# The first mixer's six projections as seven products of half-size blocks each

## The chip, the core and the metric

The kernel runs on one core of a Trainium2 chip. Its engines work side by side, each through its own list of instructions, and they meet only at semaphores. TensorE (PE in the profile, its weight loads are PEld) multiplies, VectorE (DVE) and ScalarE (ACT) do elementwise work and empty the accumulation banks, GpSimd (POOL) does elementwise work and starts DMAs, SyncE (SP) starts the DMAs that bring the weights. The metric is the device time of one execution in microseconds (us).

## What is computed

The reference is a trunk of two layers. Each layer is a mixer (two kinds of attention side by side) and a mixture of experts. All tensors are float32, with 512 tokens of width 1024. Cut to the part that the change touches:

```python
hn = rmsnorm(h, attn_norm[layer])                       # (1, 512, 1024)
zq, zk, zv, zf, dq, dk, dv = split_cols(hn @ w_in, EVEN_SPLIT)
log_f = log_sigmoid(zf + b_f)                           # 8 forget logits per token
o_a = forgetting_attention(heads(zq), heads(zk), heads(zv), log_f)
o_b = dilated_attention(heads(dq), heads(dk), heads(dv), dil_slopes)
h = h + from_heads(concat(o_a, o_b)) @ w_out
h = h + hierarchical_moe(rmsnorm(h, ffn_norm[layer]), ...)
```

`zq, zk, zv, dq, dk, dv` are six projections, each a product of `hn` (512 x 1024) with a 1024 x 512 tile of `w_in`. After the mixer come the router and 32 experts, of which each token uses two.

## The kernel before

The kernel is written engine by engine, in five blocks. What an engine does and in which order is the order of the code in its block. Semaphores with written-out counts say when it may go on. No planner moves anything.

The normed rows are transposed on TensorE (`transpose_normed`, L826) into `hnT`, which holds 1024 features as 8 blocks of 128 partitions by 512 tokens. ScalarE copies blocks 0 to 3 of each 128-token chunk out of the bank, VectorE blocks 4 to 7 (both functions are called `norm_out`). The four chunks of `x` come through SP's queue, before anything else.

The six weight tiles lie in four buffers `W0` to `W3`. Tiles 0, 1, 2 are the query, key and value of the dilated attention (DIL), tiles 3, 4, 5 those of the forgetting attention (FOX). Tiles 4 and 5 come into `W0` and `W1` when tiles 0 and 1 are used up. For queries and keys `project_features` (L856) makes four groups of 128 features by 512 tokens. Each group sums 8 matmuls of 128 x 128 weights with 512 moving columns in bank 6 or 7, and ScalarE and VectorE empty the group in halves (`features_out`). For values `project_rows` (L868) makes four groups of 128 tokens by 512 features in the same way, emptied by `rows_out`. A float32 matmul shows as two instructions in the profile, so one tile is 64 of them. `s_pj` counts finished groups, `s_pjA` and `s_pjV` the copies.

TensorE's order is: the four transposes, tile 0, eight small matmuls for the forget logits (L1205), tile 1, the first group of tile 2, the scores of the first two DIL heads (`first_scores`, L887), the rest of tile 2, `attention(DIL)`, tiles 3 and 4, the first group of tile 5, two heads' scores, the rest of tile 5, `attention(FOX)`, `mixer_out(0)`, the experts. Score banks are 0 to 2. VectorE frees each of them by its masking pass (L1580).

After tile 0's copies VectorE goes through the forget logits: a chain of small instructions on 8 partitions (L1926 to L1943), part of it with ScalarE (L1457 to L1460). GpSimd stores the result to memory (L765) and loads it back as rows of `Q` and `K` when all DIL scores are done.

SP's queue holds the loads of later stages in a written order: three of the seven first down tiles of the experts (into `D0`, `D1`, `D4`) once tile 0 is done, the gate and up tiles of the experts as the `W` buffers come free, 8 MB of zeros to the buffer of expert results, and then, in `before_routing`, the mixer's output weights as soon as all FOX scores are done (L439).

Of the kernel before, what the change touches and what calls it, by code (L numbers as in the profile page):

```python
# [91 lines left out]
def trunk(nc, x, attn_norm, ffn_norm, final_norm, e_w_in, e_b_f, e_w_out, o_w_in, o_q_norm, o_kv_norm,  # L92
# [87 lines left out]
    with ctx:  # L180
# [72 lines left out]
        zf = [D[3][0:8, 512 * i:512 * i + 512] for i in range(4)]  # L253
        zf_part = [PT[0:8, 0:512], PT[0:8, 512:1024], D[2][0:8, 64:576]]
# [21 lines left out]
        first_bank = (3, 1)  # L276
# [43 lines left out]
        s_heads = sem("head_constants_loaded")  # L320
# [18 lines left out]
        s_pjV = sem("proj_out_dve")  # L339
        s_aug = sem("position_rows")  # L340
# [58 lines left out]
        s_kzero = sem("zeros_made")  # L399
# [30 lines left out]
        def _(sp):  # L430
            for c in range(C):
                sp.dma_start(h[:, c, :], x[0, 128 * c:128 * c + 128, :]).then_inc(s_x[c], 16)
# [121 lines left out]
            for half in range(2):  # L554
                sp.dma_start(W[0][:, :].rearrange("p (k n) -> p k n", k=KD)[:, :, 256 * half:256 * half + 256],
                             ewin_v[:, :, DIL0 + 256 * half:DIL0 + 256 * half + 256])\
                  .then_inc((s_half, s_ld["W0"])[half], (16, 48)[half])
# [25 lines left out]
            sp.wait_ge(s_pj, 8)  # L583
            load_cols("W1", w_tile(1), ewin_v, EVEN_COLS[5], 512)
            sp.wait_ge(s_pj, 12)
            load_gate_up(0, 0)
            sp.wait_ge(s_pj, 16)
            load_gate_up(0, 1)
            sp.wait_ge(s_kzero, 1)
            for lay in range(2):  # L590
                zero_expert_rows(lay)
            sp.wait_ge(s_cst, 32)
            load_down(0, 2)
            sp.wait_ge(s_pj, 20)
            load_gate_up(0, 2)
            sp.wait_ge(s_pj, 24)
# [28 lines left out]
            sp.wait_ge(s_pj, 30)  # L625
            load_gate_up(1, 0)
            sp.wait_ge(s_pj, 34)
            load_gate_up(1, 1)
            sp.wait_ge(s_pj, 44)
            load_gate_up(1, 2)  # L630
            sp.wait_ge(s_pj, 52)
# [14 lines left out]
        def _(pool):  # L646
# [14 lines left out]
            def load_gain(v):  # L661
# [5 lines left out]
                           ).then_inc(s_heads, 16)  # L667
            pool.dma_start(bf_sb[:, :], e_b_f.rearrange("a n -> n a")).then_inc(s_heads, 16)
# [86 lines left out]


            pool.dma_start(zf_w, ewin_v[:, :, ZF0:ZF0 + H]).then_inc(s_small, 16)
            nc.gpsimd.memset(K[64:128, :, :], 0.0).then_inc(s_kzero, 1)
            pool.wait_ge(s_kzero, 1)
            pool.wait_ge(s_nt, 8)  # L760
            alibi_rows(H)
# [40 lines left out]
        def _(pe):  # L802
# [396 lines left out]
            for c in range(C):  # L1199
                transpose_normed(c)  # L1200
# [833 lines left out]
```

## Time and profile before

| | us |
|---|---|
| median of 3 runs | 1081.38 |
| lowest, highest | 1079.98, 1083.04 |
| the profiled execution: device time | 1083.63 |
| the profiled execution: span from first to last instruction | 1081.5 |
| TensorE busy in the span | 996.5 |
| VectorE, ScalarE, GpSimd busy | 389.3, 230.5, 91.2 |

The profile is of one execution. Its times start at the first instruction, and the device time has 2.1 us outside the span. A row of the timeline gives start, duration, engine, line, operation, output and inputs; in brackets stand the idle time ahead of it and what ended that. The duration of a single matmul row includes its way through the array, so the rate of matmuls is read from the distance of their starts. PEclk is the granted TensorE clock, 1.00 for 2.4 GHz and 0.50 for 1.2 GHz.

### The profile page before, as it was taken

Reading aid. Unit: us, or ns where it says so; the run is one execution under the profiler, and the core shown is the slowest. Engines: PE = TensorE matmul, PEld = TensorE weight load, DVE = VectorE, ACT = ScalarE, POOL = GpSimd, SP = SyncE. Lnnn points to the kernel's source line nnn. Section 1 sums busy time; section 2 is a strip of 40 time slices with the busy share of each in tenths; the row PEclk is TensorE's granted clock in tenths of the full one; section 3 lists DMA queues with packets and bytes.
Section 4 is the critical chain, followed back from the end, with each engine's and each line's share of the span. In section 5 each row is a group of like instructions: output and inputs, shape, how many; then the busy total and the mean of one; then the engine's idle time right before and its main releaser. Section 6 shows DMA issues by size and latency. Waiting matters only on the chain.

```text
span 1081.5 us, 12870 instructions
## 1 busy us (share of the span) xinstructions
PE 996.5 (92%) x5140; PEld 576.3 (53%) x5140; DVE 389.3 (36%) x1106; ACT 230.5 (21%) x576; POOL 91.2 (8%) x102
## 2 busy tenths in 40 slices
PE   5999999999998899997879999989999999998976
PEld 3444644455455566665434647536455666665642
DVE  3213811354155332222234317448126333222215
ACT  3212710254011000000022226437112000000002
POOL 2000000001001111111101001000100011111100
PEclk9999999999999999999999999999999999999999
DMA  9640208956228999999999220024634899999996
GB/s 323 227 158 15 78 1 218 232 212 236 101 78 300 415 421 419 419 419 418 419 363 346 111 78 1 11 78 161 235 122 173 310 420 419 421 419 420 418 385 245
DMA packets 64125, 276.95 MB, mean 256 GB/s; under 512 B 12851, under 2 KB 17443, under 8 KB 39994
## 3 DMA queue, kind: packets, MB, share of 16 engines
q1 hardware_dynamic: 53808, 257.48, 61.8%
q0 software_dynamic: 10256, 18.64, 4.9%
q8 instruction: 41, 0.67, 0.3%
q14 instruction: 20, 0.16, 0.0%
HBM read 261.94 MB, written 30.44 MB: 270 GB/s over the span
## 4 chain that ended last, share of the span: by engine, by line
PE 66%; DMA 19%; DVE 6%; issue 4%; SPq 3%; POOL 1%; ACT 1%; POOLq 0%; DVEq 0%
PE bank L856 13%; PE bank L947 10%; PE bank L868 9%; PE bank L1070 9%; DMA K<-rows,small 8%; PE bank L887 6%; PE bank L1084 5%; DMA D<-in_moe_w_down 4%; PE bank L901 3%; DMA hnT<-in_moe_w_down 3%; PE bank L917 2%; PE bank L1264 2%; SPq L455 2%; DMA expert_rows<-K,small 1%; PE bank L981 1%
## 5 line engine op out<-in xcount | busy, mean ns | idle before, releaser
L856 PE MATMUL bank<-hnT,W 128*128 128x512 f32 x336 | 145.1, 593 | 0.8 <-ACT hnT L1358 0.8
L1084 PE MATMUL bank<-D,PT 128*64 128x512 f32 x416 | 103.8, 603 | 10.4 <-DMA D<-in_moe_w_down 10.0
L856 PEld LDWEIGHTS bank<-hnT,W 128*128 128x128 f32 x336 | 63.5, 190 | 80.5 <-issue 79.5
L1070 PE MATMUL bank<-W,PT 128*64 128x256 f32 x640 | 78.3, 385 | 10.3 <-DMA W<-in_moe_w_up 4.1
L1786 DVE SCALAR_TENSOR_TENSOR PT<-bank,small,PT 128x256 f32<-128x256 f32 x32 | 15.5, 484 | 200.9 <-PE bank L1070 200.9
L1808 DVE SCALAR_TENSOR_TENSOR K<-K,small,bank 128x512 f32<-128x512 f32 x64 | 47.8, 747 | 95.4 <-PE bank L1084 95.2
L1070 PE MATMUL bank<-W,cst 128*64 128x256 f32 x640 | 77.9, 383 | 1.5 <-DMA W<-in_moe_w_up 1.5
L1390 ACT ACTIVATE P<-P,nm 128x128 f32<-128x128 f32 (+5 forms) x128 | 68.4, 537 | 30.0 <-DVE nm L1580 29.5
L887 PE MATMUL bank<-K,Q 128*128 128x256 f32 (+3 forms) x256 | 70.4, 416 | 2.2 <-DVE nm L1580 1.0
L868 PE MATMUL bank<-W,hnT 128*128 128x512 f32 (+2 forms) x256 | 71.8, 440 | 0.0
L1430 ACT ACTIVATE PT<-bank 128x256 f32<-128x256 f32 x32 | 12.3, 384 | 268.9 <-PE bank L1076 268.9
L1070 PEld LDWEIGHTS bank<-W,PT 128*64 128x64 f32 x640 | 51.8, 137 | 29.5 <-issue 11.1
L1084 PEld LDWEIGHTS bank<-D,PT 128*64 128x64 f32 x416 | 36.6, 139 | 56.3 <-issue 47.4
L1070 PEld LDWEIGHTS bank<-W,cst 128*64 128x64 f32 x640 | 54.2, 139 | 18.0 <-DMA W<-in_moe_w_up 2.4
L694 POOL DMA_INDIRECT expert_rows<-K,small x30 | 30.3, 1009 | 346.5 <-DVE K L1808 320.4
L947 PE MATMUL bank<-K,oT 128*128 128x512 f32 x128 | 58.7, 599 | 0.0
L868 PEld LDWEIGHTS bank<-W,hnT 128*128 128x128 f32 x256 | 40.4, 190 | 31.1 <-issue 31.1
L947 PE MATMUL bank<-Q,oT 128*128 128x512 f32 x128 | 55.4, 594 | 1.7 <-ACT oT L1406 1.7
L1580 DVE CUSTOM_DVE_ANT_0 P<-bank,cst 128x128 f32<-128x128 f32 (+1 forms) x96 | 46.1, 489 | 27.4 <-PE bank L887 26.1
L1059 PEld LDWEIGHTS bank<-cst,K 128*128 128x128 f32 x256 | 30.9, 193 | 42.8 <-DMA K<-rows,small 35.6
L1059 PE MATMUL bank<-cst,K 128*128 128x128 f32 x256 | 37.0, 288 | 17.5 <-DMA K<-rows,small 17.4
L887 PEld LDWEIGHTS bank<-K,Q 128*128 128x128 f32 x256 | 41.1, 190 | 16.8 <-DVE nm L1580 5.4
(245 smaller groups left out, 1356.1 us busy)
## 6 DMA issues: line engine op xcount, KB each, us to landing
D<-in_moe_w_down SPq DMA_DIRECT2D x48, 1024.0 KB, 21.4
W<-in_moe_w_gate SPq DMA_DIRECT2D x40, 1024.0 KB
W<-in_moe_w_up SPq DMA_DIRECT2D x36, 1024.0 KB, 20.8
hnT<-in_moe_w_down SPq DMA_DIRECT2D x12, 1024.0 KB, 19.2
W<-in_e_w_in SPq DMA_DIRECT2D x5, 2048.0 KB
expert_rows<-K SPq DMA_DIRECT2D x2, 4096.0 KB, 34.6
V<-in_moe_w_gate SPq DMA_DIRECT2D x6, 1024.0 KB
Q<-in_moe_w_gate SPq DMA_DIRECT2D x6, 1024.0 KB
```

The lines of the kernel that those rows point to most:

```text
L694: pool.indirect_dma_start(out=rows[lay], out_offset=bass.IndirectOffsetOnAxis(ap=idx_col, axis=0), in_=src, in_offset=None, bounds_check=l ...
L856: last = nc.tensor.matmul(b[:, :], w[:, k, 128 * fb:128 * fb + 128], hnT[:, k, :], start=(k == 0), stop=(k == KD - 1))
L868: last = nc.tensor.matmul(b[:, at:at + width], hnT[:, k, 128 * c:128 * c + 128], w[:, k, c0:c0 + width], start=(k == 0), stop=(k == KD - 1))
L887: nc.tensor.matmul(bank[b % 3][:, 0:n], Q[:, u, 128 * i:128 * i + 128], K[:, kv, k0:k0 + n], start=True, stop=True).then_inc(s_qk, 1)
L901: last = nc.tensor.transpose(bank[pt_bank[j]][:, 128 * a:128 * a + 128], P[:, u % 2, at:at + 128], ident)
L947: last = nc.tensor.matmul(bank[g % 2][:, :], oT[:, c, k, :], w_out[half][:, k, :], start=(k == 0), stop=(k == KD - 1))
L1059: last = nc.tensor.transpose(bank[half][:, 128 * k:128 * k + 128], src.rearrange("p (x k) -> p k x", k=KD)[:, 4 * half + k, :], ident)
L1070: last = nc.tensor.matmul(bank[b][at, 0:256], XT[k // 4][:, k % 4, at], w[:, 256 * k:256 * k + 256], start=(k == 0), stop=(k == KD - 1))
L1084: last = nc.tensor.matmul(bank[5 + half][at, :], hT[:, 128 * c + 64 * a:128 * c + 64 * a + 64], d[:, col:col + 512], start=(c == 0), stop= ...
L1390: nc.scalar.activation(blk, blk, ACT.Exp, bias=nm[:, b % 8:b % 8 + 1], scale=-1.0, accum_out=den[:, b % 8:b % 8 + 1]).then_inc(s_exp, 1)
L1580: nc.vector.tensor_tensor_reduce(out=P[:, u % 2, p_col(f, i):p_col(f, i) + n], in0=bank[b % 3][:, 0:n], in1=cst[:, at + width - n:at + wid ...
L1808: nc.vector.scalar_tensor_tensor(rows[:, at], rows[:, at], own[:, p:p + 1], bank[5 + half][:, :], ALU.mult, ALU.add).then_inc(s_ye, 1)
```

## The change

Each tile's product is made in quarters. `hnT` is cut into B11, B12 (features 0 to 511, tokens 0 to 255 and 256 to 511) and B21, B22 (features 512 to 1023). A weight tile is cut in the same manner into a11, a12 (output columns 0 to 255, input features in two halves) and a21, a22 (output columns 256 to 511). Four sums of weight quarters, S1 to S4, and four of row quarters, T1 to T4, give seven products in place of eight:

- the order of the products is a11 B11, a12 B21, S1 T1, S2 T2 (on top of the first), a22 T4, S3 T3 (on top of the fourth), S4 B22 (on top of the third);
- each product is 2 x 4 matmuls of 128 x 128 weights with 256 moving columns; they use banks 6, 3, 7, 6, 4, 6, 7;
- ScalarE copies out four partial results (`parts_out`), VectorE makes the four output quarters from them and the banks (`quarter_sum`);
- the T sums are made once by VectorE (`sum_rows`), the S sums of tile 0 by GpSimd and those of tiles 1 to 5 by VectorE (`sum_weights`), each four instructions of 128 x 1024. Two sets of S buffers lie in `D0`, `D1` and in the half of `oT` that only FOX attention writes; T lies in `D3`, `D4`; S3 replaces a21 in place.

Around that, the first half of W0 is loaded ahead of `x` chunks 2 and 3, and the first product of tile 0 stands between the transposes of chunks 1 and 2. The scratch of the forget logits moves to `oT` and `P`. The zeros are written after tile 1 rather than after tile 3. The downs of experts 0, 1 and 6 (loaded after tile 0 before) and 2 (loaded behind the zeros before) come after tile 5. Counts on semaphores follow.

```diff
@@ sync
             for c in range(C):
+                if c == 2:
+                    load_first_half(0)
                 sp.dma_start(h[:, c, :], x[0, 128 * c:128 * c + 128, :]).then_inc(s_x[c], 16)
...
-            sp.wait_ge(s_pj, 4)
+            sp.wait_ge(s_pj, 7)
             load_cols("W0", w_tile(0), ewin_v, EVEN_COLS[4], 512)
-            for e in (0, 1, 6):
-                load_down(0, e)
...
+            sp.wait_ge(s_pj, 42)
+            for e in (0, 1, 2, 6):
+                load_down(0, e)
             load_gate_up(0, 3)
@@ gpsimd
+            def sum_weights(n):
+                pool.wait_ge(*landed(f"W{n % 4}", ("even", n)))
...
+                nc.gpsimd.tensor_tensor(s1, a21, a22, ALU.add).then_inc(s_wsum, 1)
+                pool.wait_ge(s_wsum, 4 * n + 1)
+                nc.gpsimd.tensor_tensor(s2, s1, a11, ALU.subtract).then_inc(s_wsum, 1)
+                nc.gpsimd.tensor_tensor(a21, a11, a21, ALU.subtract).then_inc(s_wsum, 1)
+                pool.wait_ge(s_wsum, 4 * n + 2)
+                nc.gpsimd.tensor_tensor(s4, a12, s2, ALU.subtract).then_inc(s_wsum, 1)
@@ tensor
+            def quarter_products_rest(n, product):
...
+                if n:
+                    pe.wait_ge(s_pjV, before)
+                pe.wait_ge(s_xsum, 1)
+                pe.wait_ge(s_wsum, before + 1)
+                product(bank_t, s1, T1, True)
+                pe.wait_ge(s_pjA, before + 1)
+                pe.wait_ge(s_xsum, 2)
+                pe.wait_ge(s_wsum, before + 2)
+                product(bank_r, s2, T2, False)
+                pe.wait_ge(s_xsum, 3)
+                product(bank_s, a22, T4, True)
...
+            transpose_normed(0)
+            transpose_normed(1)
+            quarter_product = quarter_products(0, False, first_rows, next_rows)
+            transpose_normed(3)
+            quarter_products_rest(0, quarter_product)
@@ vector
+            sum_rows()
+            quarters_out(0, -0.125, Q)
...
             nc.vector.tensor_scalar(zf[3], zf[2], -1.0, None, ALU.mult).then_inc(s_zfv, 1)
-            features_out(K, 1.0, H)
             dve.wait_ge(s_masks, 16)
-            first_probs(DIL)
-            rows_out()
+            sum_weights(1)
+            quarters_out(1, 1.0, K)
+            sum_weights(2)
+            quarters_out(2, 1.0, V, DIL)
             attention(DIL)
...
+            sum_weights(3)
+            sum_weights(4)
+            quarters_out(3, -0.125, Q)
+            sum_weights(5)
+            quarters_out(4, 1.0, K)
+            quarters_out(5, 1.0, V, FOX)
             attention(FOX)
```

How the order of instructions shifts is shown at three places. First TensorE from the transposes to the start of tile 1. A row is line, operation, output and inputs, shape, count, and the semaphores waited for (`projected` is `s_pj`, `proj_out_act` and `proj_out_dve` are `s_pjA` and `s_pjV`). Before:

```order
L826 MATMUL bank<-cst,Q 128x128 x3
L856 MATMUL bank<-hnT,W 128x512 [waits half_of_first_tile_loaded,norm_t_out_dve,norm_t_out_act]
L856 MATMUL bank<-hnT,W 128x512 x15
L856 MATMUL bank<-hnT,W 128x512 [waits proj_out_dve,proj_out_act,loaded_W0]
L856 MATMUL bank<-hnT,W 128x512 x7
...
L1205 MATMUL bank<-hnT,D 8x512 [waits small_loaded]
L1205 MATMUL bank<-hnT,D 8x512 x7
L856 MATMUL bank<-hnT,W 128x512 [waits proj_out_dve,proj_out_act,loaded_W1]
```

And in the changed kernel (`row_quarters_summed` is the T sums, `weight_quarters_summed` the S sums):

```order
L860 MATMUL bank<-cst,Q 128x128 x3
L915 MATMUL bank<-D 128x256 [waits weight_quarters_summed,row_quarters_summed]
L915 MATMUL bank<-D 128x256 x7
L915 MATMUL bank<-D 128x256 [waits weight_quarters_summed,row_quarters_summed,proj_out_act]
...
L1301 MATMUL bank<-hnT,D 8x512 [waits small_loaded,norm_t_out_dve,norm_t_out_act]
L1301 MATMUL bank<-hnT,D 8x512 x7
L915 MATMUL bank<-hnT,W 128x256 [waits proj_out_dve,proj_out_act,loaded_W1]
L915 MATMUL bank<-hnT,W 128x256 x15
L915 MATMUL bank<-D 128x256 [waits weight_quarters_summed,row_quarters_summed,proj_out_dve]
L915 MATMUL bank<-D 128x256 x7
```

In a tile two products now need only `hnT` and the weights as loaded, and the third waits for sums that another engine makes.

Second, VectorE at the end of the forget logits. Before:

```order
L1938 SCALAR_TENSOR_TENSOR D<-D 8x512 [waits forget_act]
L1940 MEMSET D 8x512 [waits forget_dve]
L1941 SCALAR_TENSOR_TENSOR D<-D 8x512 [waits dve_order]
L1943 TENSOR_SCALAR D<-D 8x512 [waits forget_dve]
L1561 TENSOR_SCALAR K<-bank 64x512 [waits projected] x4
L1580 ISA P,nm<-bank,cst 128x128 [waits scores_ready,masks_loaded]
```

And in the changed kernel:

```order
L2094 SCALAR_TENSOR_TENSOR oT<-oT 8x512 [waits forget_act]
L2096 MEMSET oT 8x512 [waits forget_dve]
L2097 SCALAR_TENSOR_TENSOR oT<-oT 8x512 [waits dve_order]
L2099 TENSOR_SCALAR oT<-oT 8x512 [waits forget_dve]
L1712 TENSOR_TENSOR D<-W 128x1024 [waits loaded_W1,masks_loaded]
L1714 TENSOR_TENSOR oT<-D,W 128x4x256 [waits weight_quarters_summed]
L1715 TENSOR_TENSOR W<-W 128x4x256
L1717 TENSOR_TENSOR oT<-W,oT 128x4x256 [waits weight_quarters_summed]
L1684 SCALAR_TENSOR_TENSOR K<-bank,PT 64x2x256 [waits proj_out_act,projected]
```

The sums of tile 1's weights (L1712 to L1717) stand behind the whole chain of the forget logits.

Third, GpSimd at its start. Before:

```order
L668 DMA bf_sb<-in_e_b_f 8x1
L757 DMA D<-in_e_w_in 128x8x8
L758 MEMSET K 64x4096
L671 DMA Q<-in_const_aug 2x4096 [waits norm_transposed,zeros_made]
L672 DMA K<-in_const_aug 2x4096
```

And in the changed kernel:

```order
L796 MEMSET K 64x4096
L788 ISA
L788 TENSOR_TENSOR D<-W 128x1024 [waits half_of_first_tile_loaded,loaded_W0,pool_order]
L790 TENSOR_TENSOR D<-D,W 128x1024 [waits weight_quarters_summed]
L791 TENSOR_TENSOR W<-W 128x4x256
L793 TENSOR_TENSOR D<-W,D 128x1024 [waits weight_quarters_summed]
L693 DMA Q<-in_const_aug 2x4096 [waits norm_transposed]
```

The four sums of tile 0 stand ahead of the two small DMAs that fill the position rows of `Q` and `K`.

## Rows read from the trace of the kernel before

**Rows 1.** The page: busy shares; TensorE's clock and bytes moved in 40 equal slices.
```profile
PE 996.5 (92%) x5140; PEld 576.3 (53%) x5140; DVE 389.3 (36%) x1106; ACT 230.5 (21%) x576; POOL 91.2 (8%) x102
...
PEclk9999999999999999999999999999999999999999
...
GB/s 323 227 158 15 78 1 218 232 212 236 101 78 300 415 421 419 419 419 418 419 363 346 111 78 1 11 78 161 235 122 173 310 420 419 421 419 420 418 385 245
```

**Rows 2.** Chain that ended last: start us, us, what.
```profile
17.66 27.70 PE bank L856 x64
45.37 1.83 PE bank L1205 x16
47.20 27.66 PE bank L856 x64
74.87 6.87 PE bank L868 x16
...
86.45 20.60 PE bank L868 x48
...
139.24 55.13 PE bank L856 x128
...
205.96 20.60 PE bank L868 x48
...
350.13 7.13 PE bank L1070 x64
```

**Rows 3.** Timeline of TensorE, projections of layer two with 160 moving columns.
```profile
601.96 8.86 PE L868 MATMUL bank<-W,hnT 128*128 128x160 f32 x64
610.65 34.50 PE L856 MATMUL bank<-hnT,W 128*128 128x512 f32 x80
```

**Rows 4.** Timeline of the start: ScalarE's wait for chunk 1, TensorE's transposes of chunks 1 to 3.
```profile
8.91 1.06 ACT L1313 ACTIVATE V<-h 128x1024 f32<-128x1024 f32 x1 [2.17 <-DMA h<-in_x]
...
11.97 4.87 PE L826 MATMUL bank<-cst,Q 128*128 128x128 f32 x24 [1.30 <-DVE Q L1538]
```

**Rows 5.** Groups of one shape: busy us, mean ns; transposes, first and second mixer.
```profile
L826 PE MATMUL bank<-cst,Q 128*128 128x128 f32 x32 | 6.8, 401 | 10.0 <-DVE Q L1538 10.0
L840 PE MATMUL bank<-cst,Q 128*128 128x128 f32 x32 | 4.0, 272 | 0.0
```

**Rows 6.** Timeline of VectorE, first and last of the eight forget-logit rows.
```profile
47.27 0.74 DVE L1928 TENSOR_SCALAR D<-bank,bf_sb 8x512 f32<-8x512 f32 x1 [1.09 <-PE bank L1205]
...
56.11 0.41 DVE L1943 TENSOR_SCALAR D<-D 8x512 f32<-8x512 f32 x1
```

**Rows 7.** VectorE's groups of the shapes that the change adds.
```profile
L1808 DVE SCALAR_TENSOR_TENSOR K<-K,small,bank 128x512 f32<-128x512 f32 x64 | 47.8, 747 | 95.4 <-PE bank L1084 95.2
...
L1878 DVE TENSOR_TENSOR h<-h,hnT 128x1024 f32<-128x1024 f32 x4 | 4.9, 1224 | 3.0 <-DMA hnT<-expert_rows 2.9
```

**Rows 8.** Timeline of GpSimd and VectorE: one small copy beside GpSimd, one alone.
```profile
660.31 2.75 POOL L791 COPY K<-oT 64x3072 f32<-64x3072 f32 x1 [71.09 <-DVE oT L1997]
...
661.55 1.53 DVE L1575 COPY P<-sinks 128x4 f32<-128x4 f32 x1
...
669.75 0.16 DVE L1575 COPY P<-sinks 128x4 f32<-128x4 f32 x1
```

**Rows 9.** Two TensorE pauses (timeline), and stretches behind them: busy, PEclk, DMA, GB/s.
```profile
724.95 2.63 PE L1281 MATMUL bank<-W,hnT 128*128 128x512 f32 x4 [2.69 <-DVE V L1566]
...
588.15 2.38 PE L868 MATMUL bank<-oT,hnT 128*128 128x512 f32 x5 [1.60 <-DVE K L1962]
...
726.00:730.00 4.00, 4.00 (x7) 1.57 (x6) 0.69 (x1) 0.59 (x1) 0.00 (x0) 0.57 0.00 0
589.00:593.00 4.00, 4.00 (x11) 1.76 (x10) 0.00 (x0) 0.00 (x0) 0.21 (x1) 1.00 1.04 403
```

**Rows 10.** A stretch of FOX attention, and SP's issue of the output weights.
```profile
228.00:238.00 10.00, 10.00 (x58) 6.52 (x57) 8.77 (x35) 7.58 (x23) 0.00 (x0) 1.00 0.97 406
...
251.27 0.41 SPq L439 DMA_DIRECT2D Q<-in_e_w_out  x1
```

More of the change, by code:

```diff
@@ L552, in further_tiles @@
                     sp.wait_ge(o_["added"], 2 * C)
[L554 to L557, printed above, removed]
+            load_first_half(1)
             sp.dma_start(cst[:, C_MASKS:C_END], const_table[:, C_MASKS:C_END]).then_inc(s_masks, 16)
@@ L851, in project_features @@
                 for fb in range(blocks):
-                    if ready[0] is s_half and fb == 2:
-                        pe.wait_ge(*landed("W0", ("even", 0)))
                     b = group_start()
@@ L871, in project_rows, with quarter_products, product @@
                         last.then_inc(s_pj, 1)
-            def even_tile(n):
-                return w_tile(n), landed(f"W{n % 4}", ("even", n)) if n else (s_half, 16)
+            def quarter_products(n, rows, first, second=None):
+                a11, a12 = w_quarters(n)[0:2]
+                before = 4 * n
+                def product(out, a, b, start):
+                    for m in range(2):
+                        at = slice(128 * m, 128 * m + 128)
+                        for k in range(4):
+                            left, right = (b[:, k, at], a[:, k, :]) if rows else (a[:, k, at], b[:, k, :])
+                            last = nc.tensor.matmul(out[:, 256 * m:256 * m + 256], left, right, start=start and m + k == 0,
+                                                    stop=k == 3, skip_group_check=True)
+                    last.then_inc(s_pj, 1)
+                pe.wait_ge(*((s_half, 16) if n == 0 else landed(f"W{n % 4}", ("even", n))))
+                first()
+                if n:
+                    pe.wait_ge(s_pjA, before)
+                    pe.wait_ge(s_pjV, before - 3)
+                product(bank_r, a11, B11, True)
+                if second:
+                    second()
+                product(bank_q, a12, B21, True)
+                return product
+            def quarter_products_rest(n, product):
+                a21, a22 = w_quarters(n)[2:4]
+                s1, s2, s4 = S1[n % 2], S2[n % 2], S4[n % 2]
+                before = 4 * n
+                if n:
+                    pe.wait_ge(s_pjV, before)
[8 more added lines that the diff above has]
+                product(bank_s, a22, T4, True)
+                pe.wait_ge(s_pjA, before + 3)
+                pe.wait_ge(s_xsum, 4)
+                pe.wait_ge(s_wsum, before + 3)
+                product(bank_r, a21, T3, False)
+                pe.wait_ge(s_wsum, before + 4)
+                product(bank_t, s4, B22, False)
             def odd_cols(n, buf):
@@ L1335, in norm @@
                 if v == 0:
-                    for c in range(1, C):
-                        norm_out(c)
+                    norm_out(2)
+                    norm_out(3)
                 if v == 2:
@@ L1378, in features_out, with parts_out @@
                     nc.scalar.activation(dst[0:64, hh, :], b[0:64, :], ACT.Copy, scale=scale).then_inc(s_pjA, 1)
+            def parts_out(n, scale, between=None):
+                for at, b, part in ((1, bank_r, part1), (3, bank_t, part5), (4, bank_r, part2), (6, bank_r, part3)):
+                    act.wait_ge(s_pj, 7 * n + at)
+                    nc.scalar.activation(part, b[:, :], ACT.Copy, scale=scale).then_inc(s_pjA, 1)
+                    if at == 1 and between is not None:
+                        first_exps(between)
             def rows_out():
@@ new lines, in quarters_out, with sum_rows @@
+            def quarters_out(n, scale, dst, between=None):
+                for quarter in range(4):
+                    quarter_sum(n, quarter, scale, dst)
+                    if quarter == 0 and between is not None:
+                        first_probs(between)
+            def sum_rows():
+                dve.wait_ge(s_ntA, C)
+                dve.wait_ge(s_ntV, C)
+                for n, (out, a, b) in enumerate(((T1, B12, B11), (T2, B22, T1), (T4, B21, T2), (T3, B22, B12))):
+                    if n in (1, 2):
+                        dve.wait_ge(s_xsum, n)
+                    nc.vector.tensor_tensor(out, a, b, ALU.subtract).then_inc(s_xsum, 1)
```

204 lines of the change are left out of this document (130 added, 74 removed).

## Prediction

> **What bounds the kernel now.** The page comes first: TensorE is busy 92% of the span, the next engine 36% [rows 1]. A busy TensorE need not be the limit everywhere, so the chain of waits comes second. In the first mixer it is TensorE almost without a break: tile 0 from 17.66 to 45.37, the forget logits' 1.83 us, tile 1 to 74.86, tile 2 with two heads' scores in it to 107.05, tiles 3 to 5 with two heads' scores from 139.24 to 226.56 [rows 2]. A tile of 64 instructions costs 55.13/2 = 27.56 us, 0.4307 per instruction of 512 columns. So a smaller product here is worth its whole time, as far as the new waits leave it.
>
> Whether a shift at 226 us reaches the end is read from the bytes moved. From slice 14 on (some 350 us) the DMAs run at 415 to 421 GB/s for ten slices, the limit of the experts. In the four slices before that (243 to 351 us) they move 236, 101, 78 and 300 [rows 1]. The stream of weights therefore starts when TensorE frees the first expert buffers and not at a time of its own, and an earlier mixer starts it earlier. I let the whole shift pass.
>
> **The products.** The change removes 64 instructions of 512 columns per tile and adds 7 x 16 = 112 of 256. The nearest rows with a new weight load for every instruction are those of 160 columns: 64 from 601.96 to 610.65, 0.1358 each [rows 3]. On the line from there to 0.4307 at 512, 256 columns cost 0.2162. A product is 16 x 0.2162 = 3.46 us, a tile 24.2, and 27.56 - 24.2 = 3.35 saved per tile, 20.1 for six. The dear end is the experts' product, where two column halves with 256 moving columns share a step: 7.13/32 = 0.2228 [rows 2], 0.75 us more per tile. I take the line, because its rows have the same full-width weights.
>
> **Tile 0.** Chunk 1 lands at 8.9 and its transposes start at 11.97 [rows 4]; out of the bank they are at about 13.5. At 323 GB/s [rows 1] a megabyte takes 3.2 us, so W0's first half lands at 12.1, chunks 2 and 3 at 13.8 and 15.4, W0's second half at 18.6. The first product starts at 13.5 and is not held by its load. It starts slow: the first mixer's transposes took 401 ns against 272 of the second's [rows 5], and the 24 of the start came 0.20 us apart to nearly their end at 16.8 [rows 4], though PEclk shows full speed there [rows 1]. I charge double price up to 16, 1.3 us. First product to 18.2, eight transposes at 0.11 to 19.1, second product to 22.6, eight transposes to 23.5, copies (0.7) to 24.2. Then VectorE forms T1, one 128 x 1024 sum of 1.22 us [rows 7], to 25.4, and TensorE has nothing else to do.
>
> GpSimd's sums start at 18.6 with W0's second half. The trace has only one-input copies there, 2.75 us for 3072 elements [rows 8], 0.92 for 1024. A two-input sum costs from 0.92 to, I put it, the whole 2.75; I take twice the copy, 1.83, since two operands are read. By that S1 to S4 are ready at 20.4, 22.3, 24.1 and 25.9. TensorE wants them at 25.4 or later, so their length alone costs nothing. But VectorE's small copy at 661.55 took 1.53 us in place of 0.16 and ended with GpSimd's copy at 663.06 [rows 8]: VectorE can be held until GpSimd's instruction is over. T1 meets S3 and S4 and can be held from 0 to 1.7 us; I take 1.2. Third product at 26.6, five products of 17.3, end at 43.9. Before: 45.37. Gained: 1.5 of the 3.35.
>
> A sentence on the rule: the Trainium skill (GPSIMD Engine Reference, Key points) says that GpSimd shares its SBUF interfaces with VectorE and contends with VectorE instructions of two SBUF inputs; the held copy agrees, and every T sum is such an instruction. The same page (Performance versus the Vector engine) gives 4497 ns for a two-input sum of 2048 elements, an estimate of 2.25 us each here; no run here shows it, and by it the hold could reach 3.4 us and the gain be 2.2 us less.
>
> **Tile 1.** Its S sums stand on VectorE behind the forget logits. That chain runs from the end of the logits' matmuls at 47.20 to 56.52, 9.3 us [rows 2, 6]; the scratch moves but its instructions stay. Now the matmuls end at 43.9 + 1.83 = 45.7, the chain at 55.0, S1 at 56.3 with its semaphore. TensorE is through with the two products that need no sums at 45.7 + 6.9 = 52.6 and waits **3.7 us**. Behind the wait stands everything else of TensorE. S2 to S4 then come 1.22 apart, faster than the products use them. End at 56.3 + 17.3 = 73.6, against 74.86: gained so far 1.3. The tile saves nothing.
>
> **Tile 2.** 24.2 us and two heads' scores. Between 74.87 + 6.87 = 81.74 and 86.45 those took 4.7 [rows 2]. VectorE now makes a quarter (0.75 [rows 7]) before its first mask, which I charge at 0.4. The S sums of this tile (0.75 x 2, then 4 x 1.22) are done before the second product is. 29.3 against 107.05 - 74.87 = 32.2: gained 4.1. The last quarter's 0.75 us stands under the first transposes of the attention.
>
> **Tiles 3 to 5.** VectorE's sums for 3 and 4 start while TensorE ends the attention. Per tile VectorE has 4 x 1.22 + 8 quarter instructions at up to 0.75, some 11 of 24 us; the last quarter after a tile (1.5) lies under the 6.9 us of the next one's first products. So no wait: 3 x 24.2 + 5.1 = 77.7 against 226.56 - 139.24 = 87.3: 9.6, together **13.7**.
>
> **The queues.** Zeros go out earlier into a stretch of 15 and 78 GB/s [rows 1]. After tile 5 SP now has 8 MB instead of 4 ahead of the output weights. At 406 GB/s [rows 10] that is 20.7 us; the output weights are asked for 251.27 - 226.56 = 24.7 us after tile 5. 4 us to spare, cost nothing; below 340 GB/s they would come late by the difference, which I keep for the range. GpSimd's two small DMAs behind its sums start some 9 us later and are needed only at the scores, 80 us.
>
> **The clock.** After a pause of 2.69 us TensorE ran at 0.57 mean over the next 4 us, that is at 1.2 GHz for some 3.3 of them; after one of 1.60 it kept 1.00 [rows 9]. A drop costs half of 3.3, 1.65 us. The pauses here are 3.7 (tile 1) and 23.5 to 26.6 = 3.1 (tile 0): I charge both, 3.3. **Sum: 13.7 - 3.3 = 10.4 us.** The profiled execution took 1083.63 with 1081.5 of span; it would become 1073.2. It lies 2.25 above the median of 1081.38, which becomes **1071.0**.
>
> **Rivals.** *Shorter pauses.* T1 slips in without a hold, or a pause leaves the clock alone: one drop gives 1069.3, neither drop nor hold 13.7 + 1.2 = 14.9 and 1066.5. For: 3.1 rests on the hold, and 1.9 without it lies between 1.60 and 2.69. Against: 3.7 is longer than a pause that did drop.
> *GpSimd's sums take 2.75 us* and VectorE gets in only after the fourth: T1 at 29.6 instead of 25.4, 4.2 more than I charge, 1075.2.
> *Dear passes*: 0.2228 costs 672 x 0.0066 = 4.4, 1075.4.
> *VectorE becomes the bound.* If a sum over four runs of 256 costs twice its row, tile 1 waits 1.2 longer and the masks of tile 2 start 4.4 later: 1076.6. Against: the row's 1.22 is one element per step already.
> *The shift is lost* in the experts' stream: 1081. Against: the idle slices before it.
> *Slower.* A weight load has half the columns to hide under. If it hid badly, every pass would grow: the gain is gone at 0.2162 + 10.4/672 = 0.232 us a pass, and above 0.236 the kernel is measurably slower (0.25 gives 1094). Against: at 160 columns the loads hid under 0.1358.
>
> **How the numbers follow.** Forecast 0.42; shorter pauses 0.22; GpSimd 0.12; dear passes 0.08; VectorE 0.06; shift lost or the sums in vain 0.06; slower 0.04. The range 1066.5 to 1076.5 takes in the first four and half of VectorE's case, 0.8 and a little. What a measurement can tell from no change is 0.3%, 3.2 us: faster 0.90, within 0.06, slower 0.04.
>
> **What would show it.** In the changed profile: products 3.46 us apart inside a tile; a pause of about 3 us before the third product of tile 0 that ends with VectorE's T1, and T1 longer than 1.22 or started late beside a GpSimd sum; a pause of 3.7 us in tile 1 that ends with VectorE's first sum; PEclk near 0.5 behind each; none in tiles 3 to 5; `mixer_out` not waiting for its weights; the experts' stream at the same rate and length. I am wrong if a product takes over 3.6 us, if tile 2 or later waits for sums, or if the start of the experts shifts and the end does not.

## The result, and the profile after

The changed kernel takes 1072.58 us (median; 1071.94 to 1076.83) beside 1082.21 for the kernel before, a ratio of 0.9918 with a 95% interval of 0.9893 to 0.9943: 9 us faster, where 10.4 were forecast. A second set of its executions, beside other runs of the kernel before, gave 0.9934 (0.9911 to 0.9958) and reached from 1071.2 to 1080.8. The profile below is of the 1076.83 one, the slowest of its set, with a span of 1075.0 us against 1081.5.

The page of the changed kernel: TensorE's busy time, and then the granted clock and the GB/s by slice, to be read against [rows 1].

```profile
PE 984.3 (92%) x5428; PEld 636.3 (59%) x5428; DVE 429.8 (40%) x1146; ACT 230.4 (21%) x576; POOL 100.6 (9%) x106
...
PEclk9899999999999999999999999999999999999999
...
GB/s 336 158 35 251 219 2 79 79 313 241 98 98 323 416 419 420 419 420 419 416 383 333 86 78 2 11 78 172 226 128 154 321 417 420 420 420 420 419 400 257
```

TensorE has lost only 12 us of busy time and VectorE has gained 40. The one slice of PEclk at 8 is the second, 27 to 54 us, from tile 0's third product to the start of tile 1.

The chain of waits of the changed kernel in the first mixer (start, length, what), the answer to [rows 2]:

```profile
14.21 5.16 PE bank L915 x16
20.25 3.46 PE bank L915 x16
25.41 3.21 DVE D L1701
28.66 20.32 PE bank L915 x80
48.98 1.88 PE bank L1301 x16
...
60.06 1.22 DVE D L1712
61.41 26.10 PE bank L915 x112
...
92.23 17.27 PE bank L915 x80
...
141.40 55.45 PE bank L915 x256
...
218.84 1.11 PE bank L982 x10
...
243.31 9.54 DMA Q<-in_e_w_out
252.99 37.02 PE bank L1028 x82
```

L915 is the new product. From tile 2 on it runs at full rate: 80 instructions in 17.27 us, 256 in 55.45. Ahead of that stand two waits for VectorE, for T1 (L1701) and for tile 1's S1 (L1712), and the five products of tile 0 took 20.32 us where 80 instructions take 17.27. Tile 0 ends at 48.98, 3.6 us later than before. Tiles 1 to 5 win that back and more: FOX attention starts at 218.84 in place of 226.56. At the end of it stands a third wait, for the output weights, which the kernel before did not have.

The three waits in the timeline of the changed kernel, with the instructions of VectorE and GpSimd around the first:

```profile
22.87 2.35 POOL L791 TENSOR_TENSOR W<-W 128x1024 f32<-128x1024 f32 x1
25.18 2.33 POOL L793 TENSOR_TENSOR D<-W,D 128x1024 f32<-128x1024 f32 x1
...
25.41 3.20 DVE L1701 TENSOR_TENSOR D<-hnT 128x1024 f32<-128x1024 f32 x1
...
28.66 9.96 PE L915 MATMUL bank<-D 128*128 128x256 f32 x32 [4.08 <-DVE D L1701]
...
61.41 0.97 PE L915 MATMUL bank<-D 128*128 128x256 f32 x2 [3.50 <-DVE D L1712]
...
252.99 11.27 PE L1028 MATMUL bank<-Q,oT 128*128 128x512 f32 x22 [2.26 <-DMA Q<-in_e_w_out]
```

T1 starts 0.23 us after GpSimd's fourth sum (L793) and ends at 28.61, 1.1 us behind that sum's end at 27.51; the later T sums take 1.22 each. It got to its work only when GpSimd was through. TensorE by stretch of 4 us (busy time, PEclk, DMA share, GB/s):

```profile
24.00:28.00 4.00, 0.57 (x6) 0.94 1.05 387
28.00:32.00 4.00, 3.34 (x8) 0.50 1.07 387
32.00:36.00 4.00, 4.00 (x15) 0.71 0.84 232
60.00:64.00 4.00, 2.59 (x7) 0.71 0.06 12
64.00:68.00 4.00, 4.00 (x18) 0.87 0.00 0
```

Behind both pauses the clock is at its lower level, 1.2 GHz, behind the first for longer.

### The profile page after: what moved, and what is told of

Its sections match the earlier page's. It is cut to its first block, busy times and chain, and to the rows that moved or that the text cites. A ratio compares the mean times of both kernels' runs of the same rounds, so it can differ in the third digit from the quotient of the medians.

```text
span 1075.0 us, 13527 instructions
## 1 busy us (share of the span) xinstructions
PE 984.3 (92%) x5428; PEld 636.3 (59%) x5428; DVE 429.8 (40%) x1146; ACT 230.4 (21%) x576; POOL 100.6 (9%) x106
## 4 chain that ended last, share of the span: by engine, by line
PE 66%; DMA 20%; DVE 6%; issue 4%; SPq 3%; POOL 1%; ACT 1%; POOLq 0%; DVEq 0%
PE bank L915 13%; PE bank L1028 10%; PE bank L1151 10%; DMA K<-rows,small 10%; PE bank L964 6%; PE bank L1165 5%; PE bank L900 4%; PE bank L888 3%; DMA hnT<-in_moe_w_down 3%; PE bank L982 3%; PE bank L998 2%; DMA D<-in_moe_w_down 2%; PE bank L1360 2%; PE bank L1062 1%; DMA expert_rows<-K,small 1%
## 5 line engine op out<-in xcount | busy, mean ns | idle before, releaser
L1028 PEld LDWEIGHTS bank<-Q,oT 128*128 128x128 f32 x128 | 24.8, 195 | 34.2 <-issue 33.1
L711 POOL DMA_INDIRECT K<-rows,small x32 | 32.8, 1023 | 131.1 <-DVE small L1861 122.0
L915 PE MATMUL bank<-D 128*128 128x256 f32 x144 | 36.7, 417 | 7.6 <-DVE D L1701 4.1
L1532 ACT ACTIVATE PT<-bank,small 128x256 f32<-128x256 f32 x32 | 15.2, 474 | 120.5 <-PE bank L1151 118.5
```

Of the source, the lines that this page charges most:

```text
L711: pool.indirect_dma_start(out=dst, out_offset=None, in_=h_dram[lay], in_offset=bass.IndirectOffsetOnAxis(ap=idx_col, axis=0), bounds_check ...
L915: last = nc.tensor.matmul(out[:, 256 * m:256 * m + 256], left, right, start=start and m + k == 0, stop=k == 3, skip_group_check=True)
L1028: last = nc.tensor.matmul(bank[g % 2][:, :], oT[:, c, k, :], w_out[half][:, k, :], start=(k == 0), stop=(k == KD - 1))
```

## The experiments

The theory: three costs stand in the way of the smaller products, and they are separate. T1 is held by a GpSimd sum; tile 1's sums stand behind the forget logits; and each pause of TensorE also costs a stretch at half clock. Rivals: T1 is long for a reason of its own; VectorE is so full that a wait only moves; the clock falls for another reason; the shift is lost later. The table gives for each run the ratio to the kernel before, then from its profile, in us: start of tile 0's third product, length of its five last products, start of tile 3, the wait for the output weights, the first 82 instructions of the mixer's output ("pieces" in the expectations), and what is left from its start to the end of the span.

| run | ratio | third product | five products | tile 3 | wait | output | rest |
|---|---|---|---|---|---|---|---|
| changed kernel | 0.9918 | 28.66 | 20.32 | 141.40 | 2.26 | 37.02 | 822.0 |
| c0 | 0.9934 | 28.71 | 20.43 | 141.56 | 2.04 | 37.13 | 826.0 |
| e1 | 0.9909 | 26.52 | 19.22 | 138.16 | 1.54 | 35.43 | 822.3 |
| e2 | 0.9858 | 26.61 | 19.12 | 132.73 | 1.11 | 35.43 | 821.7 |
| e3 | 0.9860 | 27.57 | 17.27 | 135.56 | none | 35.46 | 819.2 |
| e4 | 0.9836 | 26.32 | 17.53 | 130.85 | 2.00 | 37.13 | 825.9 |
| e5 | 0.9911 | 27.47 | 19.22 | 139.10 | 0.94 | 35.43 | 822.6 |
| e6 | 0.9902 | 27.33 | 19.22 | 138.96 | 1.00 | 35.43 | 822.8 |
| e7 | 0.9932 | 26.17 | 19.17 | 138.96 | 1.10 | 35.43 | 816.7 |
| e8 | 0.9826 | 27.10 | 17.53 | 131.63 | 1.44 | 35.43 | 819.2 |
| e9 | 0.9808 | 27.24 | 17.53 | 131.77 | filled | 35.19 | 818.1 |

The intervals reach 0.0016 to 0.0027 to either side. In e3 TensorE waited for ScalarE alone at that place, 0.69 us, as in the kernel before.

**c0.** The changed kernel, unedited ("the unchanged kernel" in the later expectations).

> The changed kernel again, nothing edited, as the base of the runs beside it. In the profiled execution of it that I have, TensorE waited 2.26 us for the output weights at 252.99 and ran at half clock behind that, and once more at 327.9; that execution took 1076.8 where three others took 1072 to 1073. If these two places belong to that one execution, a new profile near 1072.5 lacks at least one of them; if they belong to the change, both are there again and the difference between executions lies elsewhere. The pauses of about 4 us ahead of the third product of tile 0 and 3.5 us in tile 1 are there in either case, each with half clock behind it.

The wait for the output weights is there again, 2.04 us, and the half clock behind it, so it does not belong to that one execution. The other drop, at 327.9 to 331.7 in the first profile, is not at that place; here the clock falls behind a wait of 2.04 us for the first gathered rows, at 335. So that one varies. Both profiles have the same waits in tiles 0 and 1 within 0.05 us, and both start the mixer's output at the same time (252.94 and 252.99). The 3.9 us by which this span is longer all come after that (826.0 against 822.0 us).

**e1.** The hold alone.

```
                 pool.wait_ge(s_wsum, 4 * n + 2)
+                pool.wait_ge(s_xsum, 4)
                 nc.gpsimd.tensor_tensor(s4, a12, s2, ...)
```

> GpSimd's fourth sum of tile 0 waits until VectorE's four T sums are done; nothing else is edited. Theory (VectorE's T1 is held until GpSimd's running instruction is over): T1 takes 1.22 us instead of 3.20, the third product starts near 26.7 instead of 28.66, 2.0 us earlier; if the clock still falls behind the remaining pause of about 2.1 us, 2.0 us less in all (0.998), if it doesn't, 2.0 + 2.8 = 4.8 us less (0.9955). Rival (T1 is long for a reason of its own, as its operands' layout or the first use of that buffer): T1 stays near 3.2 us and the time does not change.

GpSimd, VectorE and TensorE in its timeline:

```profile
22.73 2.35 POOL L791 TENSOR_TENSOR W<-W 128x1024 f32<-128x1024 f32 x1
30.27 2.35 POOL L794 TENSOR_TENSOR D<-W,D 128x1024 f32<-128x1024 f32 x1 [5.18 <-DVE D L1702]
...
25.24 1.23 DVE L1702 TENSOR_TENSOR D<-hnT 128x1024 f32<-128x1024 f32 x1
...
26.52 8.86 PE L916 MATMUL bank<-D 128*128 128x256 f32 x32 [2.11 <-DVE D L1702]
```

T1 falls from 3.20 to 1.23 us, so the rival is out. The clock still falls behind the pause of 2.11 us that is left, but costs less, 19.22 - 17.27 = 1.95 against 3.16 in c0. Tile 3 starts 3.4 us earlier than in c0, between the two outcomes of the theory. The measured times (0.9909 beside 0.9934) are too close to show 3.4 us by themselves.

**e2.** The order on VectorE alone.

```
             sum_rows()
+            dve.wait_ge(s_wsum, 4)
+            sum_weights(1)
             quarters_out(0, -0.125, Q)
...
             dve.wait_ge(s_masks, 16)
-            sum_weights(1)
             quarters_out(1, 1.0, K)
```

> VectorE makes the four weight sums of tile 1 right behind the T sums, ahead of tile 0's output quarters and so ahead of the forget logits; nothing else is edited. Theory (tile 1 waits because its sums stand behind the forget-logit chain, and the clock falls because of that pause): the pause of 3.50 us ahead of tile 1's third product goes, and with it the half clock behind it, 1.65 us: 5.1 us less in all (0.995). Rival (VectorE is full there): the quarters of tile 0 come 4.9 us later and the wait moves to the accumulation banks or to tile 2, so that 0 to 2 us are gained. Rival (the shift is lost at the output weights or in the experts' stream): tile 1 ends 5 us earlier and the end does not move.

In its chain of waits, the first product of tile 0; then, from the end of the logits on, one piece, tile 1 and the first two products of tile 2, 9 x 3.46 and no pause; and in its timeline, T1 and the two T sums behind it beside GpSimd's last two sums:

```profile
14.24 4.62 PE bank L915 x16
...
47.56 31.28 PE bank L915 x144
```
```profile
23.13 2.35 POOL L791 TENSOR_TENSOR W<-W 128x1024 f32<-128x1024 f32 x1
25.43 3.33 POOL L793 TENSOR_TENSOR D<-W,D 128x1024 f32<-128x1024 f32 x1
...
24.89 1.66 DVE L1701 TENSOR_TENSOR D<-hnT 128x1024 f32<-128x1024 f32 x1
26.59 4.51 DVE L1701 TENSOR_TENSOR D<-hnT,D 128x1024 f32<-128x1024 f32 x2
```

The pause is gone and nothing takes its place. Tile 3 starts 8.8 us earlier than in c0: 5.4 from tile 1, where 5.1 were expected, and 3.4 in tile 0, which this edit does not touch. There T1 came 0.6 us earlier than in c0, at 24.89, while GpSimd was still in its third sum. It got in between the third and the fourth (1.66 us), and now the fourth was held by T1 (3.33) and then the next T sum by the fourth (4.51 for two). So whether tile 0 loses 2 us is decided by a few tenths of a microsecond at the start, and differs from execution to execution: e3 and e7 also went this way (T1 1.78 and 1.50), c0 the other (3.15). What came earlier in them is the end of tile 0's first product: it took 4.62 us here, 4.54 and 4.56 in e3 and e7, but 5.16 and 5.34 in the two profiles of the changed kernel. Why its length varies stays open. The measured 8 us (0.9858 beside 0.9934) hold some of that luck.

**e3.** The clock alone, with the sums as they were.

```
+                if n in (0, 1):
+                    pe.wait_ge(s_ntA, 3)
+                    pe.wait_ge(s_ntV, 3)
+                    for _ in range(4):
+                        nc.tensor.matmul(bank[0][:, 0:512], ident, cst[:, 0:512], ...)
                 if n:
                     pe.wait_ge(s_pjV, before)
                 pe.wait_ge(s_xsum, 1)
```

> In tiles 0 and 1 TensorE runs four additional products of 128 x 512, 3.45 us together, whose result nobody reads, in the pause ahead of the third product; the sums and their waits are as in the changed kernel. They end at about 28.0 in tile 0, where the third product started at 28.66, and at about 61.4 in tile 1, where it started at 61.41. Theory (the half clock follows from TensorE's pause): the third products start where they did, the granted clock stays 1.00 behind them, and 2.7 us in tile 0 (5.5 us of work at half clock) and 1.65 us in tile 1 come back, 4.4 us less in all (0.996). Rival (the clock falls there for another reason, as the program's start): half clock as before, the same time, or up to 0.3 us more.

Its stretches (the same columns as above), then T1 in its timeline, and its chain of waits behind the two pauses:

```profile
24.00:28.00 4.00, 4.00 (x13) 1.00 1.06 389
28.00:32.00 4.00, 4.00 (x20) 1.00 1.05 386
...
56.00:60.00 4.00, 3.94 (x16) 1.00 0.06 12
60.00:64.00 4.00, 4.00 (x20) 1.00 0.00 0
```
```profile
24.96 1.78 DVE L1706 TENSOR_TENSOR D<-hnT 128x1024 f32<-128x1024 f32 x1
```
```profile
27.57 17.27 PE bank L915 x80
...
57.26 24.41 PE bank L915 x112
```

The clock stays at 2.4 GHz and the five products of tile 0 take 17.27 us, 3.16 less than in c0; the 112 behind tile 1's pause take 24.41 in place of 26.10. That is 4.85 where 4.4 were expected. In tile 1 the edit does not shorten the pause, it only fills it: the third product comes 10.67 us after the end of the logits' matmuls at 46.59, in c0 10.67 (50.91 to 61.58). In tile 0 T1 was done at 26.74 by the luck of e2, some 1.9 us earlier than in c0, but the filling ran to 27.57 and held the third product 0.8 us. So the other 1.1 of the 6.0 us by which tile 3 starts earlier are that luck less these 0.8.

**e4.** The edits of e1 and e2, and two products of 128 x 512 in what is left of tile 0's pause.

> Three edits together: GpSimd's fourth sum of tile 0 waits for the T sums, VectorE makes tile 1's weight sums right behind the T sums, and TensorE fills what is left of tile 0's pause with two products of 128 x 512 that nobody reads, 1.7 us. Theory (hold, order and clock are three separate costs and add up): third product of tile 0 at 26.5, its five products in 17.3 at full clock, tile 0 done at 43.8, tile 1 without a pause done at 70.0 where the unchanged kernel's profiles have 80.5 to 80.7: 10.5 us less than the unchanged kernel, near 1063 (0.983 of the kernel before). Rival (the early mixer meets the weights' stream, and what is won there is waited for later): as the run with tile 1's sums early alone, 1066.9 (0.986).

From its chain of waits:

```profile
26.32 17.53 PE bank L916 x80
45.69 31.28 PE bank L916 x144
```

Third product at 26.32, five products in 17.53, tile 1 done at 69.90 in place of 80.6 in c0: the three costs add up as the theory says, 10.7 us where 10.5 were expected. They are 2.4 at the third product (0.5 of it an earlier start of T1), 2.9 in the five products and 5.4 in tile 1. The ratio is the theory's 0.983 and not the rival's 0.986 by the middle, and its interval (0.9820 to 0.9853) ends just below the latter, but overlaps that of e2 itself (0.9835 to 0.9882); the profile is what separates them.

**e5.** Each of GpSimd's four sums in four instructions of 128 x 256 (`in_parts`); the last of them as an example.

```
-                nc.gpsimd.tensor_tensor(s4, a12, s2, ALU.subtract).then_inc(s_wsum, 1)
+                in_parts(s4, a12, s2, ALU.subtract)
```

> GpSimd makes each of tile 0's four sums in four pieces of 128 x 256; the sums and their order are the same. Theory (a VectorE instruction with two operands in SBUF waits until GpSimd's running instruction is over, and the other way round): T1 is held for one piece of about 0.6 us at most, so it takes at most 1.9 us in place of 3.15 to 3.20, and the third product of tile 0 starts at 27.3 or earlier. Rival (both engines are slowed in proportion to what they move together): T1 takes 2 to 3 us however the sums are cut.

The last sum's four pieces, and T1:

```profile
26.29 6.71 POOL L791 TENSOR_TENSOR D<-W,D 128x256 f32<-128x256 f32 x4
...
25.81 1.60 DVE L1707 TENSOR_TENSOR D<-hnT 128x1024 f32<-128x1024 f32 x1
```

T1 takes 1.60 us. The four pieces, 2.77 us where no T sum is under way, take 6.71, because the T sums get in between them. The two engines take turns by instruction; they don't share in proportion. Chunk 3 was 0.4 us later here than in the changed kernel's profile, hence 27.47 and not 27.3 or earlier.

**e6.** No sums on GpSimd: VectorE makes S1 to S3 of tile 0 ahead of the last chunk's copy (`sum_weights(0)`, which leaves S4 out here), S4 behind the T sums.

```
                 norm_out(c)
+                if c == 2:
+                    sum_weights(0)
                 norm_out(c + 1)
             sum_rows()
+            last_weight_sum(0)
```

> GpSimd makes no sums. VectorE makes S1 to S3 of tile 0 in the 3.64 us in which it waits for the last chunk's transposes, and S4 behind the T sums: 3 x 1.22 us in the gap. Theory (GpSimd's part costs through the hold alone): T1 takes 1.22 us, the third product starts at 26.5 to 26.8, as in the run with GpSimd's last sum later, and the time is that run's, 1 to 5 us below the unchanged kernel. Rival (VectorE is full there): the last chunk's copy comes later, the third product starts at 28 or later and the time is that of the unchanged kernel or more.

T1 takes 1.23 us, and TensorE's pause is 2.11 as in e1. The third product starts at 27.33 and not at 26.5 to 26.8, because the whole start was later in this execution (the last chunk's copy ran at 25.26, in e1 at 24.45). 0.9902 beside e1's 0.9909: GpSimd's help in tile 0 gains nothing here that VectorE could not do in its own gap.

**e7.** The output weights' second half later.

```
                 sp.wait_ge(s_zero, 32)
-                load_cols("K", ...)
                 sp.wait_ge(s_pv, 8 * (lay + 1))
+                load_cols("K", ...)
```

> The second half of the mixer's output weights (into K) is asked for when the last products of the attention are done, some 7 us after the first half (into Q), and not 0.45 us after it; nothing else is edited, the 8 MB of expert weights stay ahead of both. In the unchanged kernel's two profiles the first half landed 9.54 and 9.33 us after its issue and TensorE waited 2.26 and 2.04 us for it. Theory (the two halves come side by side and share the DMA engines): alone the first half lands within 7.5 us, TensorE doesn't wait for it and keeps the full clock there, 3.7 to 4 us less. Rival (what matters is the queue ahead of it): it lands after 9 us or more as before, the wait and the time stay.

SyncE's issues and TensorE's first use:

```profile
240.88 0.41 SPq L466 DMA_DIRECT2D Q<-in_e_w_out  x1
248.39 0.41 SPq L466 DMA_DIRECT2D K<-in_e_w_out  x1
...
249.40 7.11 PE L1028 MATMUL bank<-Q,oT 128*128 128x512 f32 x16 [1.10 <-DMA Q<-in_e_w_out]
```

Alone on the queue the first half still took 8.4 us. e1, e2, e5 and e6, with both halves on it, had 8.2 to 8.8. The wait of 1.10 us is likewise that of the runs without this edit. The theory (sharing) falls; its 7.5 us were too short for the load itself.

**e8.** e4 with 4 MB of expert weights moved behind the output weights.

```
-            load_gate_up(0, 3)
-            load_down(0, 4)
-            load_down(0, 5)
             before_routing(0, ewout_v)
...
                 load_cols("K", ...)
+                if lay == 0:
+                    load_gate_up(0, 3)
+                    load_down(0, 4)
+                    load_down(0, 5)
```

> The run with both pauses out, and besides that 4 of the 8 MB of expert weights that stood ahead of the mixer's output weights now come behind them, so that 4 MB stand ahead as in the kernel before. Theory (the larger queue ahead makes the first half of the output weights late): it lands within 8.1 us of its issue as in the profile of the kernel before, TensorE's wait of 2.0 us and the half clock behind it are gone, up to 3.7 us less than the run with both pauses out. Rival (a load of 2 MB takes 8.2 to 9.5 us from issue to landing whatever stands ahead, and TensorE is there 7.4 us after the issue): the landing and a wait of 0.8 to 2 us stay, and the time is the same within 2 us.

The first use of the output weights:

```profile
242.41 4.96 PE L1035 MATMUL bank<-Q,oT 128*128 128x512 f32 x11 [1.44 <-DMA Q<-in_e_w_out]
```

Issued at 233.55, landed 8.7 us later by the chain of waits, with a wait of 1.44. The queue ahead is not the cause either; the rival holds. The DMA engines had moved nothing in the 3 us before the issue, nor in the last 1.3 us before it in the changed kernel's profile. The moved 4 MB now stand right behind the output weights, which this run does not separate; e7, with nothing behind, took 8.4.

**e9.** e4 with two products of 128 x 512 ahead of the wait for the output weights.

```
+                if lay == 0:
+                    stay_busy(2, 512)
                 pe.wait_ge(s_oev, 8 * (lay + 1))
```

> The run with both pauses out, and besides that TensorE runs two products of 128 x 512 that nobody reads, 1.7 us, ahead of its wait for the output weights. Theory (the half clock behind that wait follows from the pause): the mixer's output takes 35.4 us for its first 82 pieces, as in profiles whose pause was 1.5 us or less, and not 37.1 as after a pause of 2 us; 0 to 1.7 us less than the run with both pauses out, by how often that pause is long there. Rival (the clock falls there for another reason): 37.1 remains.

The chain of waits there, in e9 and then in e4:

```profile
241.11 1.91 PE bank L1097 x4
243.02 35.19 PE bank L1034 x82
```
```profile
232.77 9.29 DMA Q<-in_e_w_out
242.19 37.13 PE bank L1034 x82
```

35.19 against 37.13, as the theory says. But e4 had waited 2.00 us, and e8, with 1.44 and no filling, has 35.43. When the load landed in e9 is not seen, only that it was not after 243.02, 9.3 us after its issue; so that the filling kept the clock here is not shown by this profile alone. This is the best version: 1062.74 us (1059.98 to 1063.89), 0.9808 of the kernel before (0.9784 to 0.9832). Against e8, run beside it with 0.9826 (0.9801 to 0.9852), the difference is within the intervals.

**e10.** The kernel before, unedited.

> The kernel before, unedited, for a second profile of it. If the wait for the first half of the output weights is the change's doing, TensorE again goes on within 8.1 us of the load's issue and waits for ScalarE last, as in the first profile; if the landing varies from execution to execution whatever the kernel, a wait for the load may show here too.

```profile
251.85 0.41 SPq L439 DMA_DIRECT2D Q<-in_e_w_out  x1
...
260.00 4.53 PE L947 MATMUL bank<-Q,oT 128*128 128x512 f32 x10 [0.72 <-ACT oT L1406]
```

Again ScalarE last, 8.15 us after the issue. So the kernel before had the load within 8.15 us in both profiles, and e3 within 8.10; the other changed kernels had it in 8.2 to 9.5 where TensorE waited for it. Why it varies stays open.

## Why the prediction was right, and where its terms were off

**The products: right.** 256 columns cost 17.27/80 = 0.2159 to 55.45/256 = 0.2166 us against 0.2162 from the line, with no sign of weight loads that don't hide. Dear passes and the slower rival are out.

**Tiles 2 to 5: right.** Tile 2 with its scores took 29.0 (80.5 to 109.50; forecast 29.3), tiles 3 to 5 took 77.44 (forecast 77.7), without a wait for sums. VectorE as the bound is out.

**Tile 1: right.** The pause was 3.50 (forecast 3.7) and ended with S1; e2 shows that the place of the sums is its whole cause. The clock behind it cost 1.7, as charged (26.10 us against 24.41 in e3).

**Tile 0: the step that was mis-sized, twice.** Third product forecast for 26.6, measured 28.66. Of these 2.1 us, 1.2 are T1's start at 25.41 instead of 24.2: the first product began at 14.14 rather than 13.5 and took 0.4 longer, the rest lies in transposes and copies. 0.8 are the hold, 2.0 instead of 1.2 and above its bound of 1.7: a GpSimd sum lasts 2.35 (the first 2.63), not 1.83. The mechanism was the one drawn from [rows 8], and of the two ways in which it could go, the profile shows the one I had made a rival of (in only after the fourth sum) while e2, e3 and e7 show the other. Then the clock: 20.32 - 17.27 = 3.05 in place of 1.65. Together 3.5 us. Tile 0 was to gain 1.5 before the clock and lost 3.6 with it.

The Trainium skill (GPSIMD Engine Reference, Specifications and Key points) has the contention of VectorE instructions with two SBUF operands; e1 and e5 agree, and show that the wait is for a whole instruction. The held copy of [rows 8], which the prediction calls in agreement, reads one operand, so it is not the case which that sentence names, and no run shows why it was held; the T sums are that case. The estimate of 2.25 us from the same page of the Trainium skill (Performance versus the Vector engine), which stood beside the sum, was the better one: 2.33 to 2.36 measured.

**The sum.** Forecast for the start of FOX attention: 10.4 us earlier. Measured: 226.56 - 218.84 = 7.7. That is 10.4 - 3.5, and 0.8 back from tile 1's pause, tile 2 and tiles 3 to 5.

**The output weights: wrong.** "4 us to spare, cost nothing" set the bytes ahead against the time of the issue. That the bytes ahead are gone by then was right:

```profile
238.00:242.00 4.00, 4.00 (x23) 2.97 (x23) 3.48 (x15) 3.07 (x10) 0.00 (x0) 1.00 0.60 250
242.00:246.00 4.00, 4.00 (x24) 1.86 (x23) 3.43 (x14) 3.02 (x11) 0.00 (x0) 1.00 0.31 89
```

These are stretches of the changed kernel (the last two columns are DMA share and GB/s): the 8 MB are through by 242. What was left out is the load itself, which has no room in the kernel before either:

```profile
259.38 4.99 PE L947 MATMUL bank<-Q,oT 128*128 128x512 f32 x11 [0.69 <-ACT oT L1406]
```

TensorE has 7.4 us of work between the issue and the mixer's output in either kernel, and ScalarE ends 0.7 later. The load was there within 8.15 us in the kernel before, and took up to 9.5 after. So there were never 4 us to spare, and each tenth by which the load lands later is waited for. The cost was 2.26 in place of 0.69 us of waiting, which puts the mixer's output in the first profile only 6.4 us ahead at its start, and behind waits of 2 us or more another 1.6 to 1.7 of clock. Neither the bytes ahead (e8) nor the second half beside it (e7) explains the later landing; its cause stays open.

The Trainium skill (SBUF — State Buffer, The DMA setup-cost knee) gives 2 us plus the bytes at 436 GB/s, an estimate of 6.8 us for this load. By that TensorE would not have waited; the runs show 8.2 to 9.5 where it waited, and they decide.

**The end: as forecast.** From the start of the mixer's output to the end of the span it is 822.0 us after, 822.1 and 821.5 before. The shift was not lost in the experts' stream, and e9 shows the same: its mixer's output starts 10.0 us earlier than in the changed kernel's profile and runs 1.8 shorter, and its ratio is 0.011, 12 us, lower. But what is left from there ranges from 816.7 to 826.0 over the profiles, which is more than any of the small terms. This stage has the same instructions in the changed kernel and in e7, and took 822.0 and 826.0 us in the two profiles of the one and 816.7 in that of the other, so a few us won ahead of it can't be read from the measured times alone.

So the median came 1.6 us above the forecast. As a ratio the forecast is 1071.0/1081.38 = 0.9904, inside the first set's interval and just below the second's (0.9911 to 0.9958). That the first set's median came so near owes something to luck: its profiled execution paid 3.5 us in tile 0 and 2.9 at the output weights (1.3 ahead of the mixer's output and 1.6 of clock behind its start, made up for within the 822.0) that had not been charged, its other three were 4 to 5 us faster for reasons that no profile shows, and the median of the second set is 1076.26 (beside 1082.52 for the kernel before). The profiled execution alone, at 1076.83 against 1073.2, would have missed by 3.6: 2.7 in the first mixer, 1.3 at the output weights less 0.4 elsewhere. What the changed kernel's faster executions did differently has no profile. T1's turn (2 to 3.4 us, as e2's tile 0 shows), the clock behind the output weights (1.7) and the stage behind the mixer's output, in which its two profiles differ by 3.9, are of the right size for it, but that is argued and not shown.

## What to carry to other kernels

When a step is made cheaper on TensorE by sums on another engine, the price is not the sums' length but their place: look for what the first sum stands behind, and put it ahead of any chain that nobody on TensorE waits for. Price a pause with the stretch at half clock behind it, and, where it can't be taken out, fill it. A transfer is in time only if its own landing, and not just the queue ahead of it, fits into the work that is left.

## What the runs showed of the hardware

- A VectorE sum with both operands in SBUF and a GpSimd sum exclude each other by whole instructions, both ways: T1 1.22 us alone, 3.20 behind a GpSimd sum that had begun 0.23 us earlier; GpSimd's sum 2.35 alone, 3.33 behind T1.
- What a clock drop costs is not fixed by the pause. In tile 0 the five products lost 3.05 and 3.16 us behind pauses of 4.08 and 4.03, 1.85 to 1.95 behind 2.11 to 2.55. In tile 1 pauses of 3.49 and 3.50 us left 112 instructions at 26.10 in most profiles and 27.32 in e7's.
- Ahead of the mixer's output the clock fell behind waits of 2.00, 2.04 and 2.26 us and kept its level behind 0.94, 1.00, 1.10, 1.11, 1.44 and 1.54. At the routing's end it fell in seven profiles (in the first of the changed kernel at 327.9, behind waits of 1.36 and 0.40 us) and not in those of c0, e1 and e7, with the same waits; this stays open.
- A 2 MB load took 8.2 to 9.5 us from issue to landing where it was waited for, with 8 MB (8.2 to 9.5) or 4 MB (8.7) asked for ahead of it, and with the second 2 MB behind it or not (8.4). In e3 and twice in the kernel before it was there within 8.10 to 8.15.
